# An attention stage reordered: first pages loaded earlier, sample probabilities turned one slot later

**Profile.** One profiled execution on the slowest core, in us unless ns is written; L12 is line 12 of the kernel. 1 busy time (PEld: TensorE's weight loads), 2 busy tenths in 40 slices (PEclk: granted clock), 3 DMA queues, 4 the chain that ended last, 5 costly groups with the idle time before them and its releaser, 6 DMA issues.

```text
span 2124.8 us, 44591 instructions
## 1 busy us (share of the span) xinstructions
PE 2074.6 (98%) x17411; PEld 2016.4 (95%) x17411; DVE 1583.2 (75%) x2505; ACT 1016.4 (48%) x1927; POOL 307.6 (14%) x491
## 2 busy tenths in 40 slices
PE   9999998998999999999999999999999999999999
PEld 7999996677999989999999999999999999999999
DVE  6766654565433798888888888899878888888876
ACT  6333323355422455555555555565555454555554
POOL 2410002454011321111121211110000000000000
PEclk9999999899999999999999999999999999999999
DMA  6323335785223154545454546495554555554563
GB/s 189 97 82 93 90 95 203 248 257 158 75 84 89 51 142 134 158 131 160 129 161 129 165 125 166 123 285 158 143 148 138 149 142 145 139 144 137 167 171 106
DMA packets 437468, 303.21 MB, mean 143 GB/s; under 512 B 17650, under 2 KB 407508, under 8 KB 437060
## 3 DMA queue, kind: packets, MB, share of 16 engines
q1 hardware_dynamic: 424100, 268.68, 44.9%
q0 software_dynamic: 13168, 32.53, 4.6%
q10 hardware_dynamic: 48, 0.02, 0.0%
HBM read 261.32 MB, written 39.85 MB: 142 GB/s over the span
## 4 chain that ended last, share of the span: by engine, by line
PE 83%; DVE 6%; DMA 3%; issue 3%; ACT 2%; SPq 2%; POOL 0%; DVEq 0%; ACTq 0%
PE ps L2428 10%; PE ps L2431 10%; PE ps L2430 10%; PE ps L2490 9%; PE ps L2492 8%; PE ps L2491 8%; PE ps L2096 7%; PE ps L2097 7%; PE ps L2100 7%; DMA d_raw<-u_rows 3%; PE ps L2325 1%; DVE w_lo L1910 1%; PE ps L2276 1%; PE ps L2344 1%; PE ps L2303 1%
## 5 line engine op out<-in xcount | busy, mean ns | idle before, releaser
L2490 PE MATMUL ps<-d_fac,w_hi 128*128 128x272 f32 x1792 | 523.4, 292 | 10.6 <-DVE w_lo L1910 5.6
L2492 PE MATMUL ps<-d_fac,w_lo 128*128 128x272 f32 x1792 | 518.2, 289 | 0.0
L2491 PE MATMUL ps<-d_fac,w_hi 128*128 128x272 f32 x1792 | 516.2, 288 | 0.0
L2096 PE MATMUL ps<-act_lo,w_hi 128*128 128x272 f32 x1280 | 349.2, 290 | 4.5 <-DVE act_lo L1661 4.5
L2490 PEld LDWEIGHTS ps<-d_fac,w_hi 128*128 128x128 f32 x1792 | 337.1, 188 | 16.4 <-issue 13.0
L2097 PE MATMUL ps<-act_hi,w_hi 128*128 128x272 f32 x1280 | 345.9, 289 | 0.0
L2491 PEld LDWEIGHTS ps<-d_fac,w_hi 128*128 128x128 f32 x1792 | 337.7, 188 | 0.0
L2492 PEld LDWEIGHTS ps<-d_fac,w_lo 128*128 128x128 f32 x1792 | 337.1, 188 | 0.0
L2100 PE MATMUL ps<-act_hi,w_lo 128*128 128x272 f32 x1280 | 265.9, 289 | 0.0
L2096 PEld LDWEIGHTS ps<-act_lo,w_hi 128*128 128x128 f32 x1280 | 241.3, 189 | 7.8 <-issue 6.3
L2097 PEld LDWEIGHTS ps<-act_hi,w_hi 128*128 128x128 f32 x1280 | 241.3, 189 | 0.0
(11 more groups left out here) (302 smaller groups left out, 4386.9 us busy)
## 6 DMA issues: line engine op xcount, KB each, us to landing
w_raw<-in_w_up SPq DMA_DIRECT2D x128, 512.0 KB, 6.5
w_raw<-in_w_down SPq DMA_DIRECT2D x100, 512.0 KB, 5.0
w_raw<-in_w_qkv SPq DMA_DIRECT2D x48, 512.0 KB, 3.7
u_rows<-t_buf POOLq DMA_DIRECT2D x128, 136.0 KB, 2.1
d_raw<-u_rows SPq DMA_DIRECT2D x31, 544.0 KB, 4.0
v_page<-in_cache_v SPq DMA_DIRECT2D x64, 256.0 KB, 5.4
w_raw<-in_w_o SPq DMA_DIRECT2D x32, 512.0 KB, 3.9
d_raw<-u_rows SPq DMA_DIRECT2D x31, 408.0 KB, 5.6
```

Source lines behind the costliest of these rows:

```text
L2096: pe.matmul(out[:, a, :], wh, l[:, cols], start=start, stop=False)
L2490: pe.matmul(out, wh[:, c % 4], lo, start=start and c == 0, stop=False, skip_group_check=not start)
L2491: pe.matmul(out, wh[:, c % 4], hi, start=False, stop=False, skip_group_check=not start)
L2492: ins = pe.matmul(out, wl[:, c % 4], hi, start=False, stop=c == UC - 1, skip_group_check=not start)
```

**Timings so far.**

- median of 3 runs: 2122.07 us (2120.09 to 2127.99)
- profiled execution: time, span: 2126.38 us, 2124.8 us
- TensorE (PE) busy: 2074.6 us, 98%
- VectorE (DVE) busy: 1583.2 us, 75%
- ScalarE (ACT) busy: 1016.4 us, 48%
- GpSimd (POOL) busy: 307.6 us, 14%
- mean granted TensorE clock: 0.992

**Reference program.**

```python
xn = rms_norm(x, g);  q, k, v = split(xn @ w_qkv);  q, k = rms_norm(q), rms_norm(k)
lf = log_sigmoid(xn @ w_fgate + b);  c = cumsum(lf)          # samples: after the cached log forgets
logits = (q @ k.T) * HEAD_DIM ** -0.5 + (c_q - c_k)          # causal
h = x + softmax(logits) @ v @ w_o                            # samples: k, v = cached pages + new tokens
y = h + square(relu(rms_norm(h) @ w_up)) @ w_down
```

**Modification.**

- The pages of K and V of the first sequence are loaded as soon as the last V product has used the first half of its operand (`unit_used` at U_V + 7), K first; before, the K pages waited for the first transposes of V and the V pages were loaded from slot 3 on. Rows 1 and 2 of the gates now follow the pages. The buffers move so that the V pages lie at the start of `act_lo`.
- On TensorE the transposes of `sprob` move from the end of slot lag 3 to lag 4, right behind that slot's prompt scores; ScalarE's copy to `spT` moves to lag 4 too, and is split in two halves of one bank each. The product with V stays last in lag 4.
- A sequence's scores (`score_seq`) move from behind the prompt scores to behind the values of the same slot.
- A mixed chunk stands two slots behind its operand's slot, not one.

```diff
-        v_page, v_page_at, o = at("v_page", [P, 2, NPG, KVC], F32, act_at)
-        k_even, _, o = at("k_even", [P, NPG, KVC], F32, o)
+        k_even, _, o = at("k_even", [P, NPG, KVC], F32, act_at)
...
+        v_page, v_page_at, o = at("v_page", [P, 2, NPG, KVC], F32, act_lo_at)
...
             ahead = page_numbers(sp, 0)
+            sp.wait_ge(unit_used, U_V + 2 * NKV - 1)
+            for p in range(NPG):
+                load_k_page(0, p, ahead[p])
+            for p in range(NPG):
+                load_v_page(0, p, ahead[p])
             sp.wait_ge(kv_turned, 1)
-            for p in range(NPG):
-                if p == 4:
-                    load_c_row(1)
-                    load_c_row(2)
-                load_k_page(0, p, ahead[p])
+            load_c_row(1)
+            load_c_row(2)
...
-                    load_v_page(b, p, here[p])
+                    if b:
+                        load_v_page(b, p, here[p])
...
             def take_spT(b):
-                act.wait_ge(s_turned, b + 1)
-                nc.scalar.copy(spT[:].rearrange("p n r -> p (n r)"), psf[:, SEQ_BANK * 512:(SEQ_BANK + 2) * 512]
-                               ).then_inc(spT_made, 1)
+                for k in range(2):
+                    act.wait_ge(s_turned, 2 * b + k + 1)
+                    nc.scalar.copy(spT[:, k * QT:(k + 1) * QT, :].rearrange("p n r -> p (n r)"), ps[:, SEQ_BANK + k, :]
+                                   ).then_inc(spT_made, 1)
...
-                for b in seq_at(u, 3):
+                for b in seq_at(u, 4):
                     take_spT(b)
...
             def turn_sprob(b):
                 pe.wait_ge(s_exp, b + 1)
-                for p in range(NPG):
-                    ins = pe.transpose(psf[:, SEQ_BANK * 512 + p * P:SEQ_BANK * 512 + (p + 1) * P],
-                                       sprob[:, p * PAGE:(p + 1) * PAGE], ident[:])
-                ins.then_inc(s_turned, 1)
+                for k in range(2):
+                    for p in range(k * QT, (k + 1) * QT):
+                        ins = pe.transpose(psf[:, SEQ_BANK * 512 + p * P:SEQ_BANK * 512 + (p + 1) * P],
+                                           sprob[:, p * PAGE:(p + 1) * PAGE], ident[:])
+                    ins.then_inc(s_turned, 1)
...
-                pe.wait_ge(spT_made, b + 1)
+                pe.wait_ge(spT_made, 2 * b + 2)
...
                 if u < NU:
                     scores(u)
-                for b in seq_at(u, 0):
-                    score_seq(b)
+                for b in seq_at(u, 4):
+                    turn_sprob(b)
...
                     values(u - VALUE_LAG)
-                for b in seq_at(u, 3):
-                    turn_sprob(b)
+                for b in seq_at(u, 0):
+                    score_seq(b)
                 for b in seq_at(u, 4):
                     s_values(b)
                 for c in range(KC - 1):
-                    if MIXED_SLOT[c] + 1 == u:
+                    if MIXED_SLOT[c] + 2 == u:
                         mixed_chunk(c)
```

More of the change, by code:

```diff
@@ L73, in fox_layer @@
         act_hi, act_at, _ = at("act_hi", [P, KC, T], F32R)
-        act_lo, _, act_end = at("act_lo", [P, KC, T], F32R)
+        act_lo, act_lo_at, act_end = at("act_lo", [P, KC, T], F32R)
         kq, kq_at, _ = at("kq", [P, NKV + NH, T], F32)
@@ L173, in fox_layer @@
         SQUARE_AT = [4, 5, 7, 8, 10, 11, 13, 14]
-        v_page, v_page_at, o = at("v_page", [P, 2, NPG, KVC], F32, act_at)
-        k_even, _, o = at("k_even", [P, NPG, KVC], F32, o)
+        k_even, _, o = at("k_even", [P, NPG, KVC], F32, act_at)
+        assert o <= act_at + 4 * UC * T
         sprob, _, o = at("sprob", [P, PAST + NS], F32, o)
@@ L180, in fox_layer @@
         gate_even, _, o = at("gate_even", [P, 2 * QT - 1, P], F32, o)
+        assert o <= act_lo_at
+        v_page, v_page_at, o = at("v_page", [P, 2, NPG, KVC], F32, act_lo_at)
+        assert act_lo_at + 4 * NPG * KVC <= act_lo_at + 4 * UC * T
         probs_more, _, o = at("probs_more", [P, SEQ], F32, o)
@@ L2397, in last_chunks @@
                     for n in range(KC):
-                        if MIXED_SLOT[n] + 1 >= NU + VALUE_LAG:
+                        if MIXED_SLOT[n] + 2 >= NU + VALUE_LAG:
                             mixed_chunk(n)
```

**Effect.** Run time stayed within half a per cent, up by 0.43%.

The changed kernel takes 2133.75 us (median of 11 runs, 2127.15 to 2138.24) against 2123.19 us for the kernel before in the same comparison: a ratio of 1.0043, 95% interval [1.0029, 1.0056]. It is slower by about 9 us; the forecast was 2116 us, in a range of 2103 to 2131.

The account below looks back on a forecast made before the run. The prediction took TensorE, busy 98% of the span, as the bound, so only its idle time and clock could be won. Its terms, -3.8 - 2.8 - 4 + 5 = about -6 us, gave 2116 us, range 2103 to 2131.

Parts of the forecast that it names:

- The new wait: Attention stage, product with V: TensorE waits for the copy to spT behind the exponential; about 0.6 us per sequence, 5 for eight.
- The relief set against it: Attention stage: with scores at their slot's end, transposes and exponential go first, so the chain to sprob starts about 1 us earlier.
- The lowered clock behind the new waits: Attention stage: gaps at the eight waits for spT lower TensorE's clock; named only in the slower case, not in the sum.
- The gain from the early pages: First sequence of the attention stage: loading its values early removes a 3.8 us wait and 4 us of lowered clock.
- the first gap: TensorE's first long gap in the attention stage, followed by a clock of 0.70 from 380 us; its end should win 4 us.
- The later mixed chunks: Attention stage: mixed chunks a slot later should remove about 2.8 us of TensorE's waits for act_lo.
- the prediction's named other side: Attention stage: every sequence waits 2 us or more for spT, the gaps lower the clock, 2134 us; chance of slower 0.18.
- a time within half a per cent: Whole kernel: time likely the same as before, since the wait for spT eats most of the gain; chance 0.47.

**Why the prediction was wrong.**

The measured cause: the copy of a sequence's turned probabilities (`sprob`, copied to `spT`) now stands in ScalarE's order behind an exponential whose logits are not ready, and TensorE waits for it in every sequence, 18.3 us in all where it was 2.9. With the transposes and the copies put back a slot earlier and all else of the change kept, the kernel ran at 0.9936 of the kernel before; with all of the change it runs at 1.0043. With the copy moved ahead of the exponential, and nothing else, it ran at 0.9946.

- **The new wait was seen, and sized far too small.** The prediction put it at 0.6 us a sequence, 5 us in all, after setting an earlier start of the chain, about 1 us, against it. That is the step that failed. Measured, the waits for `spT` and `sprob` together went from 9.3 us (2.9 and 6.4) to 18.8 (18.3 and 0.5), 9.5 us more. The whole part cost 10.6 us alone and about 23 us beside the other parts. The size stood in the trace of the kernel before. The prediction took the sequence whose product with V began at 433.10, saw the slot's logits end at 433.05 and put the copy behind them. ScalarE's rows that follow in that slot are:

```profile
433.17 0.60 ACT L1037 COPY pT<-ps 128x512 f32<-128x512 f32 x1
...
433.65 0.74 ACT L1027 ACTIVATE probs<-probs,nmax 128x512 f32<-128x512 f32 x1
```

  The exponential ended at 434.39, so a copy of 0.99 us behind it ends at 435.38, 2.28 us after 433.10 (an estimate from these rows): the 2.3 us that were measured, with no relief at all.
- **The relief set against it was not there in that size.** ScalarE's wait of 4.76 us for transposes behind a sequence's scores was to go when the scores stand last in their slot. They then stand ahead of the next slot's transposes instead, and ScalarE waits 4.23 us for those. With the scores moved alone, the wait for `sprob` stayed at 6.6 us, and the kernel gained 3.6 us.
- **The lowered clock behind the new waits stood at nothing in the sum.** It was named only as the way to the other side. In the changed kernel the clock is 0.83 in five windows of 10 us between 380 and 510 us, each at one of the waits of about 2 us; with the transposes and copies put back it is 1.00 in all of them. Of the 17.35 us between these two from the first scores to the last product with V, the waits for `spT` and `sprob` are 9.8 (18.8 against 9.0). The remaining 7.5 us go with the lowered clock: five windows at 0.83 against one (370 to 380 us, with the transposes put back) come to an estimate of 6.8 us. No run took the clock apart from the waits.
- **The gain from the early pages was sized about right.** The prediction gave the end of the first gap 3.8 us of waiting and 4 us of clock. With the early pages alone the kernel gained 9.6 us net (6.4 to 12.8 by the interval), with the granted clock at 1.00 between 350 and 500 us, where before it was 0.68 to 0.83 in four windows:

```profile
400.00:410.00 10.00, 10.00 (x104) 7.34 (x88) 3.88 (x16) 3.15 (x9) 1.24 (x2) 0.68 0.50 161
```

  That the gap made the 0.70 from 380 us is not shown. The gap ended at 364.93, and the clock had come back before it fell again (see the last section); with the scores moved alone a longer gap, 5.67 us, was followed by 1.00 from 380 us on.
- **So the parts do not add up.** Alone, early pages, late scores and later transposes change the time by -9.6, -3.6 and +10.6 us; the sum is -2.6 and the changed kernel is at +9. What does not add is the later transposes: all the rest together, the later mixed chunks included, gave -13.6 us (0.9936), and early pages and late scores alone sum to -13.2.
- **The page loads had a price that was left out.** Two rows of gates now queue behind sixteen pages, and GpSimd waits for them. TensorE waits 2.8 to 3.2 us for the first normalised probabilities in the four kernels with the rows last, and 1.1 to 2.4 in the three with the rows between the K pages as before. With the rows loaded ahead of the V pages this wait went and the ratio fell from 1.0043 to 1.0014, an interval of [1.0002, 1.0027].
- **The later mixed chunks show no gain.** They were to save 2.8 us. The 4.5 us for `act_lo` went, but 3.1 us for `late_pT` (turned probabilities of the last heads) and 1.2 us of issue came. The tail from the last product with V to the last prompt product is 34.39 us before and 34.19 after, though one chunk of about 0.8 us now stands behind it. No run changed this part alone.
- **The outcome was the prediction's named other side**: waits of 2 us or more in every sequence, lowered clocks after them, 2134 us. That the time came out so close is luck in part: the waits were 1.90 to 2.54 us, the clock fell behind five of the eight, and the late rows, worth about 6 us, were in no term of its sum. It had also called a time within half a per cent likely, and at 0.43% it was.

The Trainium skill, in TensorE: Matmul & The Clock Gate, section "Architectural detail: the array is 16× 32×32, not 1× 128×128", calls the queues of ScalarE and VectorE strict first-in first-out. The trace of the changed kernel agrees for ScalarE: in the last sequence the copies' source was complete at 514.48, and they started at 516.08, when the exponential ahead of them ended.

**What to carry to other kernels.**

When a step moves to a later slot, list for each engine what then stands ahead of it in program order and what that waits for; the step is ready when the last of these is, not when its own operands are. A wait taken off TensorE in one place is a gain only if the wait that the move creates, counted once for every repetition, is smaller. Where TensorE's clock falls beside short waits, as here, parts of a change need not add up: undo each alone before judging the whole.

**What the runs showed of the hardware.**

The granted clock was lowered at single waits of about 2 us in five of the eight sequences of the changed kernel. Windows of 4 us of the changed kernel around the seventh sequence's wait for `spT` (493.2 to 495.5):

```profile
492.00:496.00 4.00, 1.69 (x24) 1.40 (x26) 2.63 (x11) 3.12 (x9) 3.38 (x5) 1.00 0.65 251
496.00:500.00 4.00, 4.00 (x73) 3.20 (x62) 0.39 (x2) 0.00 (x0) 0.71 (x1) 0.58 0.01 4
500.00:504.00 4.00, 4.00 (x38) 3.48 (x37) 2.73 (x11) 2.20 (x7) 1.14 (x1) 1.00 0.24 80
```

TensorE is busy for 1.69 of 4 us, and the granted clock of the next 4 us, fully busy, is 0.58. It did not fall every time: after the first and the fifth sequence's waits (2.54 and 2.52 us, ended at 367.95 and 453.45) the next windows of 10 us show 1.00; behind the eighth (2.31 us, ended at 517.23) it is 1.00 too. What separates the two cases no run here shows.

A wait of 2 us is not needed either. In the kernel before, the clock was back at 0.90 to 0.96 behind the first gap and then fell to 0.50, the lower of its two levels, with no wait longer than 0.80 us in between:

```profile
372.00:376.00 4.00, 2.70 (x68) 1.83 (x76) 3.55 (x15) 1.63 (x6) 4.00 (x5) 0.96 0.99 297
376.00:380.00 4.00, 3.93 (x83) 1.36 (x64) 0.92 (x2) 0.00 (x0) 0.30 (x1) 0.50 0.98 331
```

TensorE was then at the second sequence's scores, which began at 374.40 behind waits of 0.80 and 0.71 us. With the copy ahead of the exponential it fell to 0.57 from 374 to 378 us, at the end of the same sequence's scores, where the only gap in the timeline was 0.46 us. So the waits for `spT` are where the changed kernel's clock fell, and not the only place where it can.

The start of the kernel, which the change does not touch, is not the same in every execution either. Timeline of the changed kernel, two matmuls of one line and shape:

```profile
13.96 0.43 PE L2103 MATMUL ps<-act_lo,w_hi 128*128 128x272 f32 x1
...
18.92 0.29 PE L2103 MATMUL ps<-act_lo,w_hi 128*128 128x272 f32 x1
```

In the kernel before such a matmul took 0.29 us already at 12.81:

```profile
12.81 0.29 PE L2096 MATMUL ps<-act_lo,w_hi 128*128 128x272 f32 x1
```

The Trainium skill (TensorE: Matmul & The Clock Gate, section "What's actually happening") has two levels, 1.2 and 2.4 GHz, with the lower one as default until activity releases it. The 0.43 us would fit a start at the lower level that lasted longer in one execution; the window view gives 1.00 there, so no clock column here shows it. By the landmarks above, where the stage starts between 331.54 and 335.93 us, one pair of profiles can differ by up to 4.4 us ahead of any change.
